# Four column strips in the adaLN product, and two expert rounds moved into the second projection

### What is the reference?

```python
def ada_mod(c, w_ada, b_ada):                     # c (1 or 8, 2048), w_ada (2048, 12288)
    m = (jax.nn.silu(c) @ w_ada + b_ada)[:, None, :]
    return jnp.split(m, 6, axis=-1)

def decoder_layer(x, c, wl, bufs):
    sh1, sc1, gt1, sh2, sc2, gt2 = ada_mod(c, w_ada, b_ada)
    h = rms_norm(x, norm_g[0]) * (1 + sc1) + sh1
    mix, kv_rows, gv = token_mixers(h, w_in, gm_ln_g, gm_ln_b, w_s, b_s, bufs)   # w_in (2048, 5632)
    x = x + gt1 * rms_norm(mix @ w_out, norm_g[1])
    h = rms_norm(x, norm_g[2]) * (1 + sc2) + sh2
    x = x + gt2 * rms_norm(peer(h, w_q, sub_keys, expert_u, expert_v), norm_g[3])

def peer(h, w_q, sub_keys, expert_u, expert_v):   # 8 heads x 16 picks = 128 experts a token
    sc = (h @ w_q) . sub_keys ; top 16 of each half, top 16 of the sums -> eidx, gate
    a = gelu(einsum('td,thkd->thk', h, expert_u[eidx]))
    return einsum('thk,thkd->td', gate * a, expert_v[eidx])
```

### What was edited?

The modulation stage takes `w_ada` in 12 chunks of 1024 columns, each loaded in four parts along the contraction. A chunk is split into four groups of 256 columns; the product of group g goes to partitions 32g to 32g+8 of one PSUM bank. Biases and gains are laid out in the same way by GpSimd's queue, gains are folded in behind each chunk, and ScalarE's queue stores the results in two steps. In the second projection the last two of eleven pairs of chunks carry two rounds each (13 rounds in place of 11), and the output and routing stages of the second group carry four each in place of five. The number of rounds ahead of the expert stage stays 29.

```diff
-    N = 512
-    CHUNKS = 6 * D // N
+    N, SIDE, PARTS = 256, 4, 4
+    WIDE = SIDE * N
+    CHUNKS = 6 * D // WIDE
+    PER = D // WIDE
+    KP = KD // PARTS
+    FIRSTS = 2 * PER
...
+            for c in range(CHUNKS):
+                if c >= 2:
+                    sp.wait_ge(chunk_done, c - 1)
+                for q in range(PARTS):
+                    sp.dma_start(w[:, c % 2, q * KP:(q + 1) * KP], w_view[:, q * KP:(q + 1) * KP, c * WIDE:(c + 1) * WIDE])\
+                      .then_inc(w_in[c % 2][q], 16)
...
             nc.scalar.activation(act_c[:], cond[:], ACT.Silu).then_inc(silu_done, 1)
+            for lo, hi in ((0, FIRSTS), (FIRSTS, CHUNKS)):
+                act.wait_ge(folded, hi)
+                for g in range(SIDE):
+                    act.dma_start(mods_d.rearrange("r s (h g n) -> r g (s h) n", g=SIDE, n=N)[:, g, lo:hi],
+                                  mods[rows(g), lo:hi]).then_inc(stored, 16)
...
-                    for k in range(KD):
-                        last = nc.tensor.matmul(acc[j][0:ROWS, :], condT[:, k, :], w[:, j, k, :],
-                                                start=(k == 0), stop=(k == KD - 1))
...
+                for q in range(PARTS):
+                    pe.wait_ge(w_in[c % 2][q], 16 * (c // 2) + 16)
+                    for k in range(q * KP, (q + 1) * KP):
+                        for g in range(SIDE):
+                            last = nc.tensor.matmul(acc[c % 2][rows(g), 0:N], condT[:, k, :],
+                                                    w[:, c % 2, k, g * N:(g + 1) * N],
+                                                    start=(k == 0), stop=(k == KD - 1))
+                last.then_inc(chunk_done, 1)
...
+                for g in range(SIDE):
+                    last = nc.vector.tensor_tensor(mods[rows(g), c], acc[c % 2][rows(g), 0:N], bias[rows(g), c], ALU.add)
+                last.then_inc(biased, 1)
...
+                for g in range(SIDE):
+                    own = mods[rows(g), c]
+                    if section in (SC1, SC2):
+                        gain = gains[rows(g), 0 if section == SC1 else 2, half]
+                        last = nc.vector.scalar_tensor_tensor(own, own, 1.0, gain, ALU.add, ALU.mult)
+                    else:
+                        gain = gains[rows(g), 1 if section == GT1 else 3, half]
+                        last = nc.vector.tensor_tensor(own, own, gain, ALU.mult)
+                last.then_inc(folded, 1)
...
-            with pool.Fori(PH, CHUNKS // 2 + 1) as i:
+            with pool.Fori(PH, PROJ_ROUNDS + 1) as i:
                 slots.gather_round(pool, 0, i)
...
-                    if slots:
+                    if double:
+                        for k in range(R):
+                            slots.weigh(act, i * 2 + (j - SINGLES), k)
+                    elif slots:
                         for k in range(R // 2):
                             slots.weigh(act, i, R // 2 * j + k)
...
-                with act.Fori(PH - 1, CHUNKS // 2) as i:
+                with act.Fori(PH - 1, SINGLES) as i:
                     chunk_pair(i)
+                with act.Fori(SINGLES, CHUNKS // 2) as i:
+                    chunk_pair(i, double=True)
...
-            with dve.Fori(PH - 1, CHUNKS // 2) as i:
+            with dve.Fori(PH - 1, PROJ_ROUNDS) as i:
                 slots.sum_round(dve, i)
...
+SINGLES = 9
+PROJ_ROUNDS = SINGLES + 2 * (WIN // CK // 2 - SINGLES)
...
-                repeat(pool, CHUNKS // 2 + 1, lambda i: slots.gather_round(pool, 0, base + 1 + i))
+                repeat(pool, CHUNKS // 2, lambda i: slots.gather_round(pool, 0, base + 1 + i))
...
-                if slots:
-                    slots.dot(dve, base + CHUNKS // 2, t, slots.h2[:])
-                    if t:
-                        slots.add(dve, base + CHUNKS // 2, t - 1)
-            if slots:
-                slots.dot(dve, base + CHUNKS // 2, R - 1, slots.h2[:])
-                for j in range(R - 2, R):
-                    slots.add(dve, base + CHUNKS // 2, j)
...
-                repeat(dve, CHUNKS // 2 + 1, lambda i: slots.sum_round(dve, base + i))
+                repeat(dve, CHUNKS // 2, lambda i: slots.sum_round(dve, base + i))
```

More of the change, by code:

```diff
@@ L119, in modulation_stage @@
 def modulation_stage(nc, ident, ident_made, c_prompt, c_sample, w_ada, b_ada, norm_g, mods_d):
-    N = 512
-    CHUNKS = 6 * D // N
+    N, SIDE, PARTS = 256, 4, 4
[4 more added lines that the diff above has]
+    FIRSTS = 2 * PER
     w_view = w_ada[0].rearrange("(k p) n -> p k n", p=P)
-    b_row = b_ada[0:1, :]
+    rows = lambda g: slice(32 * g, 32 * g + ROWS)
     with Stage(nc, "ada") as m:
@@ L129, in modulation_stage, with section_of @@
         condT = m.sb("condT", [P, KD, ROWS])
[L130 to L134, removed]
+        w = m.sb("w", [P, 2, KD, WIDE])
+        bias = m.sb("bias", [P, CHUNKS, N])
+        gains = m.sb("gains", [P, 4, PER, N])
+        mods = m.sb("mods", [P, CHUNKS, N])
         psT = m.ps("psT", [P, KD, ROWS])
-        acc = [m.ps(f"acc{j}", [P, N]) for j in range(2)]
-        c_in, g_in = m.sem("c_in"), m.sem("g_in")
+        acc = [m.ps(f"acc{j}", [P, 512]) for j in range(2)]
+        c_in, g_in, bias_in = m.sem("c_in"), m.sem("g_in"), m.sem("bias_in")
         silu_done, turned, condT_ready = m.sem("silu_done"), m.sem("turned"), m.sem("condT_ready")
[L139 to L143, removed]
+        w_in = [[m.sem(f"w_in{j}_{q}") for q in range(PARTS)] for j in range(2)]
+        chunk_done, biased, folded, stored = (m.sem(s) for s in ("chunk_done", "biased", "folded", "stored"))
         block = m.block()
+        def section_of(c):
+            return c // PER
         @block.sync
@@ L149, in _ @@
             sp.dma_start(cond[NS:ROWS, :], c_prompt[:, :]).then_inc(c_in, 16)
[L150 to L160, removed]
+            for c in range(CHUNKS):
[4 more added lines that the diff above has]
+                      .then_inc(w_in[c % 2][q], 16)
         @block.gpsimd
         def _(pool):
-            pool.dma_start(gains[:].rearrange("r s n -> r (s n)"),
-                           bcast(norm_g.rearrange("a s n -> a (s n)"), ROWS)).then_inc(g_in, 16)
             identity(nc, pool, ident, ident_made)
+            b_view = b_ada[0:1, :].rearrange("a (c g n) -> a g c n", g=SIDE, n=N)
+            n_view = norm_g.rearrange("a s (h g n) -> a g (s h) n", g=SIDE, n=N)
+            for g in range(SIDE):
+                pool.dma_start(bias[rows(g)], b_view[:, g].to_broadcast([ROWS, CHUNKS, N])).then_inc(bias_in, 16)
+            for g in range(SIDE):
+                pool.dma_start(gains[rows(g)].rearrange("r s h n -> r (s h) n"),
+                               n_view[:, g].to_broadcast([ROWS, 4 * PER, N])).then_inc(g_in, 16)
         @block.scalar
@@ L171, in _ @@
             nc.scalar.activation(act_c[:], cond[:], ACT.Silu).then_inc(silu_done, 1)
+            for lo, hi in ((0, FIRSTS), (FIRSTS, CHUNKS)):
[3 more added lines that the diff above has]
+                                  mods[rows(g), lo:hi]).then_inc(stored, 16)
+            act.wait_ge(stored, 32 * SIDE)
         @block.tensor
@@ L180, in _ @@
             pe.wait_ge(condT_ready, 1)
[L181 to L184, removed]
-                    for k in range(KD):
-                        last = nc.tensor.matmul(acc[j][0:ROWS, :], condT[:, k, :], w[:, j, k, :],
-                                                start=(k == 0), stop=(k == KD - 1))
-                    last.then_inc(chunk_done[j], 1)
-            repeat(pe, CHUNKS // 2, chunk_pair)
+            for c in range(CHUNKS):
+                if c >= 2:
+                    pe.wait_ge(biased, c - 1)
+                for q in range(PARTS):
[6 more added lines that the diff above has]
+                last.then_inc(chunk_done, 1)
         @block.vector
@@ L194, in _ @@
             nc.vector.tensor_copy(condT[:], psT[:]).then_inc(condT_ready, 1)
[L195 to L210, removed]
+            dve.wait_ge(bias_in, 16 * SIDE)
+            dve.wait_ge(g_in, 16 * SIDE)
+            for c in range(CHUNKS):
+                dve.wait_ge(chunk_done, c + 1)
+                for g in range(SIDE):
+                    last = nc.vector.tensor_tensor(mods[rows(g), c], acc[c % 2][rows(g), 0:N], bias[rows(g), c], ALU.add)
+                last.then_inc(biased, 1)
+                section, half = section_of(c), c % PER
+                if section in (SH1, SH2):
+                    dve.wait_ge(biased, c + 1)
+                    dve.sem_inc(folded, 1)
+                    continue
+                dve.wait_ge(biased, c + 1)
+                for g in range(SIDE):
+                    own = mods[rows(g), c]
[6 more added lines that the diff above has]
+                last.then_inc(folded, 1)
 def bcast(row, n):
@@ L398, in _, with chunk_pair @@
                         .then_inc(psT_free, 1)
-            def chunk_pair(i):
+            def chunk_pair(i, double=False):
                 for j in range(2):
@@ L1194, in _ @@
```

(10 more changed lines are left out.)

### What does the profiler show before the change?

The page is one execution under the profiler, slowest core; times in us unless marked ns, Lnnn a source line. Parts: engine busy times, 40 slices in busy tenths (PEclk is TensorE's granted clock), DMA queues, the critical chain, the costliest instruction groups (busy, mean ns, idle before and its releaser), DMA issues. The chain is left out here.

```text
span 4500.3 us, 36948 instructions
## 1 busy us (share of the span) xinstructions
PE 3430.3 (76%) x11624; PEld 1915.7 (43%) x11624; DVE 2172.9 (48%) x3356; ACT 893.8 (20%) x2181; POOL 1301.7 (29%) x1200
## 2 busy tenths in 40 slices
PE   8995956765999957778395877777777778777776
PEld 1224950654788746567253323323232323223221
DVE  0002145015564367733444565555666666555554
ACT  0001021112111045511201222222322223122222
POOL 0000000002333324422234444443344444444342
PEclk9997965877999955589698999999999999999998
DMA  8885843656788748777587999999999999999997
GB/s 286 306 308 155 276 142 114 196 174 257 293 315 316 284 175 292 274 275 270 225 308 286 425 424 425 425 425 425 424 425 425 425 425 425 425 425 425 425 425 328
DMA packets 396858, 1471.17 MB, mean 327 GB/s; under 512 B 23809, under 2 KB 192441, under 8 KB 255969
## 3 DMA queue, kind: packets, MB, share of 16 engines
q0 software_dynamic: 150384, 1094.03, 59.5%
q1 hardware_dynamic: 245780, 375.20, 24.0%
q10 hardware_dynamic: 624, 1.13, 0.1%
HBM read 1436.79 MB, written 38.29 MB: 328 GB/s over the span
## 5 line engine op out<-in xcount | busy, mean ns | idle before, releaser
L1715 PE MATMUL exp_acc<-slots_v,exp_diag 128*128 128x512 f32 x1600 | 751.9, 615 | 258.8 <-ACT exp_diag L1655 245.5
L1715 PE MATMUL exp_acc<-exp_v_more,exp_diag 128*128 128x512 f32 x1568 | 741.5, 622 | 215.4 <-ACT exp_diag L1655 211.4
L537 DVE CUSTOM_DVE_ANT_0 slots_u<-slots_u,exp_h_odd 128x2048 f32<-128x2048 f32 x256 | 586.6, 2292 | 530.3 <-DMA slots_u<-in_expert_u_dram,experts 527.7
L537 DVE CUSTOM_DVE_ANT_0 slots_u<-slots_u,slots_h 128x2048 f32<-128x2048 f32 x256 | 583.7, 2288 | 244.9 <-DMA slots_u<-in_expert_u_dram,experts 189.0
L1565 POOL DMA_INDIRECT slots_u<-in_expert_u_dram,experts x392 | 384.0, 980 | 1031.0 <-DVE slots_dots L537 943.6
L1715 PEld LDWEIGHTS exp_acc<-slots_v,exp_diag 128*128 128x128 f32 x1600 | 294.9, 193 | 715.7 <-ACT exp_diag L1655 400.6
L1715 PEld LDWEIGHTS exp_acc<-exp_v_more,exp_diag 128*128 128x128 f32 x1568 | 295.8, 196 | 659.9 <-issue 450.8
L488 PE MATMUL proj_acc<-proj_w,proj_hT 128*128 128x256 f32 x2112 | 466.9, 383 | 28.6 <-ACT proj_out L411 14.5
L557 DVE SCALAR_TENSOR_TENSOR slots_sum<-slots_v,slots_weight,slots_sum 128x2048 f32<-128x2048 f32 x116 | 272.6, 2350 | 389.7 <-ACT slots_weight L550 387.9
L488 PEld LDWEIGHTS proj_acc<-proj_w,proj_hT 128*128 128x128 f32 x2112 | 403.2, 192 | 92.3 <-issue 20.8
L543 ACT ACTIVATE slots_gelu<-slots_dots 128x1 f32<-128x1 f32 x520 | 105.4, 203 | 1531.9 <-DVE slots_dots L537 1531.2
(11 more groups left out here) (265 smaller groups left out, 3152.0 us busy)
## 6 DMA issues: line engine op xcount, KB each, us to landing
ada_w<-in_w_ada_dram SPq DMA_DIRECT2D x24, 4096.0 KB
proj_w<-in_w_in_dram SPq DMA_DIRECT2D x44, 2048.0 KB, 8.2
out_w<-in_w_out_dram SPq DMA_DIRECT2D x16, 2048.0 KB, 8.3
route_w<-in_w_q_dram SPq DMA_DIRECT2D x16, 2048.0 KB
proj_d<-proj_out SPq DMA_DIRECT2D x88, 128.0 KB, 6.6
exp_h_s<-h_d SPq DMA_DIRECT2D x8, 1024.0 KB, 9.0
slots_u<-in_expert_u_dram,experts POOLq DMA_INDIRECT x392, 17.1
mix_k_s<-in_cache_kv_dil_dram SPq DMA_DIRECT2D x24, 256.0 KB
```

What stands on the lines that cost most here:

```text
L537: self.nc.vector.tensor_tensor_reduce(u, u, h2, 1.0, 0.0, ALU.mult, ALU.add, self.dots[:, e:e + 1])\
L1715: last = nc.tensor.matmul(acc[:, c * N:(c + 1) * N], lhsT, rows[:, c * N:(c + 1) * N], **flags)
```

### How long did it take before?

| what | us |
|---|---|
| median of three runs | 4496.72 (4490.52 to 4501.68) |
| the profiled execution | 4501.98, span 4500.3 |
| modulation stage, to the first load of the next stage | 372.7 |
| its store of the results issued at | 363.0 |
| second projection, about | 1050 to 1567 |
| second output stage's end (first load of routing) | 2211.2 |
| expert stage's first load | 2432.2 |

### What was expected?

TensorE was taken to limit the modulation stage, and the weight stream after the change. Modulation 89 + 7 = 96 us less and the moved rounds net 2 us less gave 4400 us, range 4372 to 4440.

### What happened to the run time?

New time over old: 0.9762, so faster.

The changed kernel takes 4390.55 us (median of four runs, 4384.55 to 4397.02) against 4499.18 us before (median of four, the profiled execution with them): a ratio of 0.9762, interval 0.974 to 0.9784. The profiled execution's span falls from 4500.3 to 4393.0 us, 107.3 us less.

| stage | before, us | after, us | difference |
|---|---|---|---|
| modulation | 372.7 | 275.8 | -96.9 |
| first group's four stages | 657.6 | 658.3 | +0.7 |
| second projection | 542.0 | 579.1 | +37.1 |
| second mixer | 355.0 | 355.9 | +0.9 |
| second output | 283.9 | 253.1 | -30.8 |

The account below looks back on a forecast made before the run.

Parts of the forecast that it names:

- main term: Modulation stage: four column strips and the folds behind each chunk, 89 + 7 = 96 us less.
- Four strips run at the same time: Modulation stage: strips run at once, so matmul work falls from 332.0 towards 83 us.
- The stream then sets the stage: Modulation stage: 100.7 MB of weights at 385 GB/s take 261 us, against roughly 350 us; 89 us less.
- The folds behind each chunk: End of modulation: four folds of 4.5 + 4.5 us behind the last product shrink to about 2 us; 7 us less.
- Moving two rounds nearly cancels: Second projection, output and routing: about 25 us more against about 27 us less, net 2 us less.
- In the projection the sum: Second projection: last two pairs of 42 us each move 22.5 MB, 56 us at 400 GB/s; about 25 us more.
- In the tails the sum: Output tail loses 14 us and about 3 us for each of three tiles, routing tail some 5; about 27 less.
- the second part: Two rounds of expert rows, 8.4 MB each, move from the output and routing tails to the second projection; net 2 us less.

### Why was the prediction right in its main term, and where its smaller steps missed?

The measured cause: **the adaLN product was limited by TensorE, four column strips took that limit away, and the stream of its weights set the time instead.** Of the 107.3 us by which the profiled span fell, 96.9 are the modulation stage's. With the same loads and folds but all products on one strip the stage took 360.6 us, with four strips 275.8 us: the strips alone give 84.8 us of it. (The two kernels' times, 4460.26 and 4390.55 us, are only 69.7 us apart. Later stages with the same code were 13 us shorter in the trace with one strip, for a reason that stays open.)

1. **Four strips run at the same time.** Forecast with 332.0 / 4 = 83 us as the bound; TensorE's busy time fell to 135.7 us, and with one strip it was 333.9 us for the same 1536 records. The fall is less than four times mainly because of the clock. TensorE worked in bursts behind each load at a granted clock of 0.67 to 0.83 in the mean, where it had 1.00 (2.4 GHz; 0.50 is 1.2 GHz). Late in the stage a burst of 32 records took 1.92 us behind a wait of 1.7 us, at 1.00, and 3.3 us behind a wait of 3.2 to 3.3 us, at 0.56 to 0.57. None of it cost the stage anything, as TensorE waited 122.1 us for weights. By the Trainium skill, "TensorEngine Tiling (Array Packing)", section Theoretical Speedup, a dimension of 32 or less allows up to four times; the traces agree, as 1.92 us for 32 records is 60 ns for one, against 333.9 us / 1536 = 217 ns on one strip.

2. **The stream then sets the stage.** Forecast 385 GB/s and 261 us; measured 409 GB/s, and the last product's end at 265.4 us. It stood at 353.1 us before, so that this term of the sum, forecast at 89 us, came out at 87.7 us. The rate was put some 6% too low. It came from dividing the rate before, 309 GB/s, by its DMA share of 0.85, which makes 364 GB/s for rows of 2 KB; with strips of 128 columns, whose rows have 2 KB, the stream ran at 386 GB/s, and at a share of 1.05. The share passes 1 when the engines are full, so that the division undershoots. Rows of 4 KB against 2 KB, in loads of 2 MB against 1 MB, are worth 15.0 us of the stage. What the better rate gave, the start took back, since the first 50 us moved only 307 GB/s. That the term came so close is in part luck.

3. **The folds behind each chunk.** Forecast 7 us, measured 9.2 us: the next stage followed 19.6 us behind the last product and now follows 10.4 us behind it. From the last product to the issue of the store it was 9.9 us and is 3.6 us, which is 6.3 us for the folds. The other 2.9 us, from that issue to the next stage, stand in no term of the forecast. All products on one strip leave this part as it is: the stage then ended 10.3 us behind its last product.

4. **Moving two rounds nearly cancels.** The direction and the smallness were right, the terms were not: forecast 25 us more in the second projection and 27 us less in the ends (tails) of the output and routing stages, 2 us net. (Its own figures, 56 - 42 us for each of two pairs and 14 + 9 + 5 us, add to 28 us on either side.) Measured were 37.1 us more and 49.4 us less. Against a kernel with the new modulation stage and the rounds where they were, the net was 8.7 us by the traces and 13.6 us by the medians. Two things were missing:
   - In the projection the sum took only the pairs' transfers at 400 GB/s. TensorE stood 21.7 us for one weight load that took 42.8 us among the gathers, and the stage then ended with gathers in flight, 18.4 us behind its last copy where it had been 3.8 us. These two waits make up 36 of the 37.1 us. With the two rounds put into the expert stage instead, the projection was 39.7 us shorter and the expert stage 38.0 us longer, and the time was 4392.48 us, the same within its interval. So the projection had no cheap room for them, though its DMA engines were not full: a share of 0.83 over the stage.
   - In the tails the sum ended at the last gather's issue, 2199.25 us. The stage ended at 2211.2 us, behind the landing. With the rounds back in the tails and their gathers cut to 8 of 128 tokens, the two stages were 7.0 and 10.3 us shorter than with full gathers. The output stage's tiles saved 3.1 us each, as forecast, but for two and not for three; the routing stage saved 18.6 us and not 5.

The forecast of 4400 us against 4390.55 us, in a range of 4372 to 4440 us, held because the term that carried it, 96 us, came out at 96.9, where a rate put too low met a start that was left out. In the second part errors of +12 and -22 us took each other off in part, and that too is luck.

### What carries over to other kernels?

Where the stationary side has few columns (here 9, on strips of 32) and TensorE is full beside a stream of weights, put independent products on the four strips: the gain ends at the stream's time, here 100.7 MB at 409 GB/s, and the last few per cent come from rows of 4 KB in place of 2 KB. Before moving prefetched work between stages, price it in both places, and by more than its bytes. Two rounds cost the expert stage 38.0 us, about their bytes at 424 GB/s, and they cost the second projection 39.7 us at a DMA share of 0.83, by holding up a weight load and the stage's end. What was won here was won at stage ends, where a barrier waits until gathers in flight have landed (5.0 us from the last issue with short ones in flight, 12 to 15 us with full ones). Close a stage with few bytes under way. Keeping a weight load that TensorE needs next out of a burst of gathers is the other thing to try; no run here did.

### What did the runs show of the hardware?

- A full set of DMA engines reads a share of 1.01 to 1.05. At that share this core moved 386 GB/s with 2 KB rows, 409 with 4 KB rows and 424 with the 8 KB rows of the experts. The Trainium skill, "DMA: Bandwidth & Descriptors", section Measured, gives 425 GB/s for 16 MB on a single core; the expert stage's 424 GB/s agrees.
- At a granted clock of 1.00, four strips of 256 elements took 1.92 us for 32 records, 60 ns each against 217 on one strip: 3.6 times as fast.
- TensorE's granted clock fell with its bursts: 1.00 (2.4 GHz) while it was full, between the two levels in the mean, 0.67 to 0.83 with four strips of 256 elements, 0.53 to 0.57 with four strips of 128. Single bursts stood at either end: 3.3 us for 32 records at 0.56 to 0.57, 1.92 us at 1.00. It cost the stage nothing, as TensorE waited for weights in each.
- Two loads of 2 MB issued among gathers landed after 42.8 and 41.2 us in place of 8.3.
